# A hybrid SSD, attention and PEER layer on one core: expert slots grouped singly from head 3 on, with the gates one dot behind

## The chip, the cores and the metric

The kernel runs on one core of one Trainium2 chip. The metric is the device time of one execution in microseconds (us). Engine names are those of the profile: PE is TensorE, PEld its weight loads, DVE VectorE, ACT ScalarE, POOL GpSimd, SP SyncE.

## The reference, cut to what matters

One decoder layer works on 512 positions of width 1024 in float32. First comes a mixer with attention and state-space heads; it is not touched here. Then comes a PEER channel mixer, which has 8 heads. For each position and head, a search over two sets of 128 keys picks 16 of 16,384 experts and gives each a gate. Each expert has a row `expert_down` and a row `expert_up`, both of width 1024:

```
idx   = top 16 of the 256 sums of two top-16 lists          (8 heads x 16 = 128 slots a position)
gates = softmax(top_s)
u     = expert_down[idx]
pre   = einsum('bthkd,btd->bthk', u, xn)                    (a dot over 1024)
act   = gelu(pre) * gates
out   = einsum('bthk,bthkd->btd', act, expert_up[idx])
```

## The kernel before, in words

The 512 positions are four tiles of 128, one position a partition. A tile has 8 heads of 16 slots, so the program has 32 heads (`q` = 0 to 31, `NQ`) and 512 slots (`s`, `NS`). For each slot GpSimd issues one indirect DMA (`gather`, L398): each partition receives the row of its own expert, down and up halves side by side, 2048 floats or 8 KB. A slot is thus 128 x 8 KB = 1,048,576 bytes. The rows land in a ring of ten buffers (`RING_E`, `rows`), and `gather(s)` waits until slot `s - 10` is done with its buffer.

Every engine has its own program, written out by hand; semaphores tie them together, and each engine runs its list strictly in order. For one group of slots (`s0`, `n_slots`):

- VectorE, `dots` (L994): for each slot it waits for the row (`row0` to `row9`), multiplies the down half by the tile `xn2` and sums it into one column of `pre`. Each dot is two instructions, the product and a read of the accumulator.
- ScalarE, `group`: it waits for the group's dots, applies Gelu to the group's columns (L581), waits for the gates (`act_ready`), and writes for each slot a diagonal matrix of the gated values (`diag`, L592).
- VectorE, `gates` (L1006): it waits for the Gelu and multiplies it by the gate, in one instruction for the group's columns. For the first group of a head a reciprocal of the softmax's sum stands ahead (L1004).
- TensorE, `expert` (L1409): for each slot two matmuls of the diagonal with the halves of the up row, which add into two PSUM banks for the tile. The second of them frees the row's buffer (`row_free`), for which `gather(s + 10)` waits.

The list `GROUPS` says how the 16 slots of a head are cut into groups: `[1, 1, 2, 4, 4, 4]` in head 0, `[4] * 4` in heads 1 to 30, `[2] * 6 + [1] * 4` in head 31. For heads 0 to 2 the four engines' programs name their groups one by one, and the out projection of the mixer is worked in between; VectorE itself adds every fourth slot there. From head 3 (`OUT_HEADS`) on all four have a loop over `GROUPS[q]`, and the search for the heads that follow is placed in it by `done`, the number of the head's slots so far: the sums of the search (`search_sums`, L959 to L967) at 4, its indices at 8, the first half of the search at 16 on VectorE, query matmuls at 8 and 12 on TensorE, the copies of their results and the exponentials of the gates at 12 and 16 on ScalarE. Once for each tile, at `done` 12 of its first head, VectorE finishes the tile before (`finish`), and SP stores it in two pieces of 256 KB. After head 31 come `final_squares` on ScalarE and `finish` on VectorE for the last tile.

Of the kernel before, what the change touches and what calls it, by code (L numbers as in the profile page):

```python
# [37 lines left out]
PH, NK, TOPK = 8, 128, 16  # L38
SLOTS = PH * TOPK
NS = 4 * SLOTS  # L40
NQ = 4 * PH
# [15 lines left out]
OUT_HEADS = 3  # L57
# [24 lines left out]

GROUPS = []
for _q in range(NQ):
    _sizes = [1, 1, 2, 4, 4, 4] if _q == 0 else [4] * 4 if _q < NQ - 1 else [2] * 6 + [1] * 4
    GROUPS.append([(_q * TOPK + sum(_sizes[:i]), _n) for i, _n in enumerate(_sizes)])
N_BEFORE = {s0: i for i, (s0, _) in enumerate(itertools.chain(*GROUPS))}
GROUP_OF = [i for i, (_, _n) in enumerate(itertools.chain(*GROUPS)) for _ in range(_n)]
# [2 lines left out]
def layer(nc, x, x_t, w_in_blocks, w_vd, norm_mix, conv_w, conv_b, dt_bias, a_log, d_skip, ssd_norm_w, sinks, w_out,  # L91
          rel_bias, bucket_line, norm_ffn, w_query, keys1_t, keys2_t, experts_du, norm_final, out):
    line_dram = nc.dram_tensor("line_scratch", (P, HEADS * LW), F32, kind="Internal").ap()
    with ExitStack() as ctx:
# [618 lines left out]
        def _(dve):  # L713
# [285 lines left out]
            def gates(s0, n_slots):  # L999
                q = s0 // TOPK  # L1000
                part = slice(s0 % 16, s0 % 16 + n_slots)
                if s0 % TOPK == 0:
                    dve.wait_ge(sem("gate_exp"), q + 1)
                    go(v.reciprocal(gsum[:, q % 2, 1:2], gsum[:, q % 2, 0:1]))  # L1004
                dve.wait_ge(sem("gelu"), N_BEFORE[s0] + 1)
                v.scalar_tensor_tensor(actv[:, part], gel[:, part], gsum[:, q % 2, 1:2], eg[:, q % 2, part],  # L1006
                                       ALU.mult, ALU.mult).then_inc(sem("act_ready"), 1)
# [120 lines left out]
            for q in range(OUT_HEADS, NQ):  # L1128
                t, r = divmod(q, PH)
                for s0, n_slots in GROUPS[q]:  # L1130
                    dots(s0, n_slots)
                    gates(s0, n_slots)
                    done = s0 + n_slots - q * TOPK
                    if q == OUT_HEADS and done == 4:
                        add_projection(NT - 1, 1)
                    if done == 4 and q + 1 < NQ:
                        search_sums(q + 1)
                    if done == 8 and q + 1 < NQ:
                        search_indices(q + 1)
                    if done == 12 and r == 0 and t:  # L1140
                        finish(t - 1)
                    if done == 16 and q + 2 < NQ:
                        search_halves(q + 2)
                    if done == 12:
                        if r == 4 and t + 1 < NT:
                            if t == 0:
                                dve.wait_ge(sem("wffn_in"), 32)
                            norm_ffn_tile(t + 1, w_ffn)
# [483 lines left out]
```

## Time and profile before

| | |
|---|---|
| device time, median of 3 runs | 1529.84 us (1529.44 to 1531.49) |
| profiled execution: span from first to last instruction | 1530.6 us |
| PE busy | 1321.5 us (86%), 4368 matmuls and 4368 weight loads |
| DVE busy | 1063.5 us (69%), 2627 instructions |
| ACT busy | 387.3 us (25%), 1044 instructions |
| POOL busy | 653.6 us (43%), 541 instructions |
| queue of the gathers (q0) | 536.90 MB, 85.1% of 16 DMA engines' span |
| TensorE's granted clock, mean | 0.962 |

For the profiled execution the profile gives its span alone, and no device time apart from it; the span lies 0.8 us over the median and inside the range of the runs. Busy shares are averages over stages with different limits: up to about 205 us the mixer runs and the DMA is used little, and from there on rows are gathered until 1520 us. A PE that is shown busy need not be the limit, since the ends of its matmuls are modelled.

### The profile page before, as it was taken

How to read it: one execution, taken by the hardware profiler on the slowest of the kernel's cores; microseconds unless marked ns; L12 is line 12 of the kernel's file. 1: busy time of each engine (PE TensorE's matmuls, PEld its weight loads, DVE VectorE, ACT ScalarE, POOL GpSimd, SP SyncE). 2: the span in 40 equal slices, each digit the busy share in tenths (PEclk: the TensorE clock that was granted, in tenths of full speed). 3: DMA queues.
4: the chain of work that ended last, by engine and by line, in shares of the span. 5: the costliest groups of instructions: out<-in, count | busy, mean ns of one | idle time of the engine just before them, and what ended most of it. 6: DMA issues, size and time to landing. Idle time of an engine off the chain costs nothing.

```text
span 1530.6 us, 13720 instructions
## 1 busy us (share of the span) xinstructions
PE 1321.5 (86%) x4368; PEld 687.8 (45%) x4368; DVE 1063.5 (69%) x2627; ACT 387.3 (25%) x1044; POOL 653.6 (43%) x541
## 2 busy tenths in 40 slices
PE   8999998898788788988888888888788878888887
PEld 5557974444343343444444444444343434444433
DVE  3646598875777777776767677777777776776664
ACT  2123462121122222222222222222122222222222
POOL 0001134534454454444554444544555545455542
PEclk9999999999999999999999999999999999999999
DMA  7640079999999999999999999999999999999996
GB/s 252 166 187 15 1 258 416 409 406 422 422 421 421 421 421 421 421 422 421 416 414 423 411 415 419 422 420 408 420 409 421 410 422 414 421 410 410 422 421 268
DMA packets 85357, 570.80 MB, mean 373 GB/s; under 512 B 10116, under 2 KB 12453, under 8 KB 18853
## 3 DMA queue, kind: packets, MB, share of 16 engines
q0 software_dynamic: 73728, 536.90, 85.1%
q1 hardware_dynamic: 11556, 33.03, 6.4%
q8 instruction: 34, 0.56, 0.1%
q14 instruction: 39, 0.31, 0.1%
HBM read 566.23 MB, written 3.67 MB: 372 GB/s over the span
## 4 chain that ended last, share of the span: by engine, by line
DMA 51%; PE 31%; DVE 10%; ACT 3%; issue 2%; POOL 1%; SPq 0%; DVEq 0%; POOLq 0%; ACTq 0%
DMA arena<-in_experts_du_dram,arena 50%; PE ps L1409 19%; PE ps L1177 5%; DVE arena L994 5%; PE ps L1348 2%; ACT arena L592 2%; DMA wide<-in_experts_du_dram,arena 1%; DVE arena L1006 1%; ACT arena L581 1%; ACT arena L444 1%; POOL arena L398 1%; PE ps L1164 1%; PE ps L1192 1%; PE ps L1200 0%; PE ps L1316 0%
## 5 line engine op out<-in xcount | busy, mean ns | idle before, releaser
L1409 PE MATMUL ps<-arena 128*128 128x512 f32 x1588 | 757.6, 625 | 119.6 <-ACT arena L592 119.4
L398 POOL DMA_INDIRECT arena<-in_experts_du_dram,arena x409 | 511.4, 1250 | 469.5 <-PE ps L1409 411.9
L1409 PEld LDWEIGHTS ps<-arena 128*128 128x128 f32 x1588 | 312.5, 201 | 529.1 <-issue 373.8
L994 DVE CUSTOM_DVE_ANT_0 arena<-arena,wide 128x1024 f32<-128x1024 f32 x204 | 246.8, 1224 | 117.3 <-DMA arena<-in_experts_du_dram,arena 116.7
L994 DVE CUSTOM_DVE_ANT_0 arena<-arena 128x1024 f32<-128x1024 f32 x205 | 247.9, 1224 | 106.9 <-DMA arena<-in_experts_du_dram,arena 106.1
L1409 PE MATMUL ps<-wide,arena 128*128 128x512 f32 x412 | 212.2, 640 | 71.4 <-ACT arena L592 71.1
L581 ACT ACTIVATE arena<-arena 128x4 f32<-128x4 f32 (+2 forms) x136 | 27.9, 205 | 904.5 <-DVE arena L994 904.5
L398 POOL DMA_INDIRECT wide<-in_experts_du_dram,arena x103 | 124.3, 1207 | 215.6 <-PE ps L1409 178.8
L592 ACT ACTIVATE arena<-ident,arena 128x128 f32<-128x128 f32 x500 | 160.9, 390 | 50.6 <-DVE arena L1006 50.3
L1409 PEld LDWEIGHTS ps<-wide,arena 128*128 128x128 f32 x412 | 77.5, 198 | 175.9 <-ACT arena L592 96.8
L1177 PE MATMUL ps<-arena 128*128 128x512 f32 x192 | 83.4, 593 | 0.0
L1383 PEld LDWEIGHTS ps<-arena,wide 128*128 128x128 f32 x640 | 74.4, 192 | 8.9 <-issue 8.9
L994 DVE CUSTOM_DVE_ANT_0 wide<-wide 128x1024 f32<-128x1024 f32 x52 | 63.6, 1224 | 20.1 <-DMA wide<-in_experts_du_dram,arena 19.6
L1383 PE MATMUL ps<-arena,wide 128*128 128x128 f32 x640 | 74.8, 275 | 0.0
L994 DVE CUSTOM_DVE_ANT_0 wide<-wide,arena 128x1024 f32<-128x1024 f32 x51 | 62.3, 1222 | 15.5 <-DMA wide<-in_experts_du_dram,arena 15.0
L444 ACT ACTIVATE arena<-ps 128x256 f32<-128x256 f32 (+1 forms) x109 | 49.0, 449 | 67.3 <-PE ps L1383 31.9
L1348 PE MATMUL ps<-wide,arena 128*128 128x512 f32 x128 | 56.9, 594 | 1.1 <-DVE h L915 1.1
L1006 DVE SCALAR_TENSOR_TENSOR arena<-arena 128x4 f32<-128x4 f32 (+2 forms) x136 | 30.3, 223 | 39.6 <-ACT arena L581 39.5
L1177 PEld LDWEIGHTS ps<-arena 128*128 128x128 f32 x192 | 36.1, 190 | 44.3 <-issue 44.2
L348 POOL TENSOR_TENSOR wide<-arena,hrow 128x512 f32<-128x512 f32 x4 | 4.7, 1168 | 116.9 <-ACT arena L444 116.8
L1383 PEld LDWEIGHTS ps<-arena 128*128 128x128 f32 x384 | 44.7, 192 | 6.0 <-issue 6.0
L941 DVE MAX8 arena<-arena 128x8 f32<-128x128 f32 x64 | 15.6, 285 | 43.6 <-ACT arena L444 43.5
(188 smaller groups left out, 988.5 us busy)
## 6 DMA issues: line engine op xcount, KB each, us to landing
arena<-in_w_in_blocks_dram SPq DMA_DIRECT2D x16, 512.0 KB, 9.6
arena<-in_experts_du_dram,arena POOLq DMA_INDIRECT x409, 13.6
wide<-in_w_query_dram SPq DMA_DIRECT2D x5, 1024.0 KB, 9.1
wide<-in_w_out_dram SPq DMA_DIRECT2D x1, 4096.0 KB, 17.8
h<-in_x_dram SPq DMA_DIRECT2D x4, 512.0 KB, 10.3
arena<-in_w_query_dram SPq DMA_DIRECT2D x2, 1024.0 KB, 6.6
wide<-in_experts_du_dram,arena POOLq DMA_INDIRECT x103, 12.9
arena<-in_x_t_dram SPq DMA_DIRECT2D x3, 512.0 KB, 7.5
```

The source lines that it names most:

```text
L398: gp.indirect_dma_start(rows[b], None, experts_du, bass.IndirectOffsetOnAxis(ap=idx[:, (q // PH) % 2, q % PH * TOPK + i:q % PH * TOPK + i ...
L444: link(act, nc.scalar.activation(o, i, func, **kw), name, n)
L581: nc.scalar.activation(gel[:, part], pre[:, part], ACT.Gelu).then_inc(sem("gelu"), 1)
L592: nc.scalar.activation(diag(s), ident[:], ACT.Copy, scale=actv[:, s % 16:s % 16 + 1]).then_inc(sem("diag"), 1)
L941: half_step(s_, v.max(pval[:, s_, 0:8], sc[s_]))
L994: v.tensor_tensor_reduce(down, down, xn2[s // SLOTS % 2], 1.0, 0.0, ALU.mult, ALU.add, pre[:, s % 16:s % 16 + 1]).then_inc(sem("dots"), 1)
L1006: v.scalar_tensor_tensor(actv[:, part], gel[:, part], gsum[:, q % 2, 1:2], eg[:, q % 2, part], ALU.mult, ALU.mult).then_inc(sem("act_ready ...
L1164: last = mm(ps[0][:, t * P:(t + 1) * P], ring[:, 0, k, :], xnT[:, t, k, :], start=(k == 0), stop=(k == KT - 1))
L1177: last = mm(bank[:].rearrange("p (t c) -> p t c", t=NT), ring[:, ring_slot(b), k, :], xnT[:, :, k, :], start=(k == 0), stop=(k == KT - 1))
L1348: ins = mm(ps[out_bank(c, b)][:], mixT[c][:, k, :], wo[:, k, b * 512:(b + 1) * 512], start=(k == 0), stop=(k == KT - 1), skip_group_check= ...
L1383: last = mm(ps[query_bank(q)][:, j * P:(j + 1) * P], w[:, k, j, :], xn2T[:, k, :], start=(k == 0), stop=(k == KT - 1))
L1409: last = mm(acc(t, b)[:], diag(s), up[:, b * 512:(b + 1) * 512], start=(s % SLOTS == 0), stop=False, skip_group_check=True)
```

## The change

In heads 3 to 31 each slot becomes a group of its own, on all four engines, since all loop over `GROUPS[q]`. On VectorE the gates of slot `s` are written behind the dot of slot `s + 1`, and those of a head's last slot directly behind its dot. `done` now takes every value from 1 to 16, so the search, the query and the finishing stay at the same numbers of slots. Heads 0 to 2 are as before. GpSimd's and SP's programs are unchanged.

```diff
-    _sizes = [1, 1, 2, 4, 4, 4] if _q == 0 else [4] * 4 if _q < NQ - 1 else [2] * 6 + [1] * 4
+    _sizes = [1, 1, 2, 4, 4, 4] if _q == 0 else [4] * 4 if _q < OUT_HEADS else [1] * TOPK
...
                 for s0, n_slots in GROUPS[q]:
                     dots(s0, n_slots)
-                    gates(s0, n_slots)
+                    if s0 % TOPK:
+                        gates(s0 - 1, 1)
+                    if s0 % TOPK == TOPK - 1:
+                        gates(s0, 1)
                     done = s0 + n_slots - q * TOPK
```

The groups of heads 3 to 30 grow from 4 to 16 in each of 28 heads, those of head 31 from 10 to 16: 28 x 12 + 6 = 342 more groups. VectorE gets 342 more gate instructions and ScalarE 342 more Gelus.

VectorE, before, the fourth slot of a steady head and what follows (ISA is the dot and its accumulator read, `row8` the row's semaphore):

```order
L994 ISA arena<-arena,wide 128x1024 [waits row7]
L994 ISA arena 128x1
L1004 RECIPROCAL arena<-arena 128x1 [waits gate_exp]
L1006 SCALAR_TENSOR_TENSOR arena<-arena 128x4 [waits gelu,dve_step]
L959 TENSOR_TENSOR arena<-arena 128x256
L962 MAX arena<-arena 128x8 [waits dve_step]
```

VectorE, after, from the second slot of such a head to the fifth (three of the seven instructions of the sums, L959 to L967):

```order
L1004 RECIPROCAL arena<-arena 128x1 [waits gate_exp]
L1006 SCALAR_TENSOR_TENSOR arena<-arena 128x1 [waits gelu,dve_step]
L994 ISA arena<-arena 128x1024 [waits row8]
L994 ISA arena 128x1
L1006 SCALAR_TENSOR_TENSOR arena<-arena 128x1 [waits gelu]
L994 ISA arena<-arena 128x1024 [waits row9]
L994 ISA arena 128x1
L1006 SCALAR_TENSOR_TENSOR arena<-arena 128x1 [waits gelu]
L959 TENSOR_TENSOR arena<-arena 128x256
...
L967 TENSOR_SCALAR arena<-arena 128x16 [waits dve_step]
L994 ISA wide,arena<-wide,arena 128x1024 [waits row0]
L994 ISA arena 128x1
```

One gate instruction of four columns has become four of one column, each behind the next slot's dot; the fourth slot's gate now stands behind the sums of the search and the fifth slot's dot.

VectorE, the end of the program, before:

```order
L994 ISA arena<-arena,wide 128x1024 [waits row1]
L994 ISA arena 128x1
L1006 SCALAR_TENSOR_TENSOR arena<-arena 128x1 [waits gelu]
L1015 SCALAR_TENSOR_TENSOR ss<-ss 128x1 [waits root_ready,fin_sq]
L1017 RECIPROCAL ss<-ss 128x1 [waits fin_root,mean_sq]
```

and after:

```order
L994 ISA arena<-arena,wide 128x1024 [waits row1]
L994 ISA arena 128x1
L1006 SCALAR_TENSOR_TENSOR arena<-arena 128x1 [waits gelu] x2
L1015 SCALAR_TENSOR_TENSOR ss<-ss 128x1 [waits root_ready,fin_sq]
L1017 RECIPROCAL ss<-ss 128x1 [waits fin_root,mean_sq]
```

Behind the last dot now stand two gates, those of slots 510 and 511, instead of the one of slot 511.

ScalarE in a steady head, before:

```order
L581 ACTIVATE arena<-arena 128x4 [waits dots]
L592 ACTIVATE arena<-ident,arena 128x128 [waits row_free,act_ready]
L592 ACTIVATE arena<-ident,arena 128x128 [waits row_free] x3
L581 ACTIVATE arena<-arena 128x4 [waits dots]
L592 ACTIVATE arena<-ident,arena 128x128 [waits row_free,act_ready]
```

and after:

```order
L581 ACTIVATE arena<-arena 128x1 [waits dots]
L592 ACTIVATE arena<-ident,arena 128x128 [waits row_free,act_ready]
L581 ACTIVATE arena<-arena 128x1 [waits dots]
L592 ACTIVATE arena<-ident,arena 128x128 [waits row_free,act_ready]
L581 ACTIVATE arena<-arena 128x1 [waits dots]
L592 ACTIVATE arena<-ident,arena 128x128 [waits row_free,act_ready]
```

A Gelu now stands ahead of each diagonal, and each diagonal, not each fourth, waits for two semaphores.

## Rows read from the trace of the kernel before

**Rows 1.** The page: span, TensorE's busy time, GB/s in 40 slices.

```profile
span 1530.6 us, 13720 instructions
...
PE 1321.5 (86%) x4368; PEld 687.8 (45%) x4368; DVE 1063.5 (69%) x2627; ACT 387.3 (25%) x1044; POOL 653.6 (43%) x541
...
GB/s 252 166 187 15 1 258 416 409 406 422 422 421 421 421 421 421 421 422 421 416 414 423 411 415 419 422 420 408 420 409 421 410 422 414 421 410 410 422 421 268
```

**Rows 2.** DMA queues: packets, MB, share of 16 engines.

```profile
q0 software_dynamic: 73728, 536.90, 85.1%
...
q8 instruction: 34, 0.56, 0.1%
q14 instruction: 39, 0.31, 0.1%
```

**Rows 3.** The gathers (L398) from 350 to 1510 us.

```profile
  PE ps L1409: 537.9, 324
...
DMA to landing us min/median/max: 10.6/13.7/20.6
```

**Rows 4.** Windows: length, then PE, PEld, DVE, ACT, POOL busy (instructions), clock, DMA, GB/s.

```profile
350.00:1510.00 1160.00, 982.91 (x2853) 480.09 (x2852) 821.22 (x2062) 278.10 (x764) 570.80 (x456) 0.95 1.01 418
...
579.34:701.74 122.40, 103.45 (x303) 50.76 (x302) 88.50 (x226) 28.25 (x78) 59.98 (x48) 0.94 1.01 421
701.74:903.48 201.74, 172.48 (x514) 85.05 (x514) 144.88 (x366) 50.66 (x138) 101.57 (x80) 0.96 1.01 416
903.48:1096.68 193.20, 162.82 (x470) 79.23 (x469) 140.46 (x364) 46.64 (x127) 94.77 (x76) 0.95 1.01 418
1096.68:1436.20 339.52, 292.23 (x868) 145.07 (x869) 240.98 (x602) 83.83 (x229) 169.01 (x133) 0.94 1.01 415
...
1436.20:1530.60 94.40, 73.26 (x162) 30.46 (x160) 56.11 (x125) 21.68 (x64) 34.65 (x29) 0.96 0.87 359
```

**Rows 5.** Timeline, VectorE's dots: start, us, ..., [idle before <- what ended it].

```profile
579.35 1.23 DVE L994 CUSTOM_DVE_ANT_0 arena<-arena,wide 128x1024 f32<-128x1024 f32 x1 [2.21 <-DMA arena<-in_experts_du_dram,arena]
...
1432.74 1.23 DVE L994 CUSTOM_DVE_ANT_0 arena<-arena,wide 128x1024 f32<-128x1024 f32 x1 [0.75 <-DMA arena<-in_experts_du_dram,arena]
1436.20 1.23 DVE L994 CUSTOM_DVE_ANT_0 arena<-arena,wide 128x1024 f32<-128x1024 f32 x1 [2.23 <-DMA arena<-in_experts_du_dram,arena]
1438.69 1.23 DVE L994 CUSTOM_DVE_ANT_0 arena<-arena,wide 128x1024 f32<-128x1024 f32 x1 [1.25 <-DMA arena<-in_experts_du_dram,arena]
1441.17 1.23 DVE L994 CUSTOM_DVE_ANT_0 arena<-arena,wide 128x1024 f32<-128x1024 f32 x1 [1.25 <-DMA arena<-in_experts_du_dram,arena]
```

**Rows 6.** Groups by form, 340 to 1531 us: busy, mean ns | idle before.

```profile
L1006 DVE SCALAR_TENSOR_TENSOR arena<-arena 128x4 f32<-128x4 f32 x113 | 25.2, 223 | 32.7 <-ACT arena L581 32.7
...
L1006 DVE SCALAR_TENSOR_TENSOR arena<-arena 128x1 f32<-128x1 f32 x4 | 0.9, 220 | 1.1 <-ACT arena L581 1.1
```

**Rows 7.** Timeline of the end, from the last slot's dot on.

```profile
1520.73 1.23 DVE L994 CUSTOM_DVE_ANT_0 arena<-arena,wide 128x1024 f32<-128x1024 f32 x1 [0.73 <-DMA arena<-in_experts_du_dram,arena]
...
1522.00 0.20 ACT L581 ACTIVATE arena<-arena 128x1 f32<-128x1 f32 x1 [1.57 <-DVE arena L994]
1522.23 0.22 DVE L1006 SCALAR_TENSOR_TENSOR arena<-arena 128x1 f32<-128x1 f32 x1 [0.27 <-ACT arena L581]
...
1522.49 0.40 ACT L592 ACTIVATE arena<-ident,arena 128x128 f32<-128x128 f32 x1 [0.29 <-PE ps L1409]
...
1522.94 1.98 PE L1409 MATMUL ps<-arena 128*128 128x512 f32 x4 [0.48 <-ACT arena L592]
...
1525.02 0.60 ACT L444 ACTIVATE wide<-ps 128x512 f32<-128x512 f32 x1
```

**Rows 8.** Timeline, TensorE in the last head; four matmul records a slot.

```profile
1483.17 6.69 PE L1409 MATMUL ps<-arena 128*128 128x512 f32 x8 [2.81 <-ACT arena L592]
...
1491.42 8.75 PE L1409 MATMUL ps<-arena 128*128 128x512 f32 x20
```

**Rows 9.** Windows, the granted clock around the first of these; columns as in rows 4.

```profile
1480.00:1490.00 10.00, 7.19 (x10) 2.90 (x10) 5.45 (x11) 2.38 (x8) 2.38 (x3) 0.66 1.02 423
```

## The prediction

> **What bounds the kernel now.** I read the page first, then windows of the gathering stage, then single dots, and at last the end.
>
> The page's row of GB/s shows two stages [rows 1]. From the seventh slice to the last but one the DMA moves 406 to 423 GB/s; only the time before that has room. A slot is 1,048,576 bytes, and at 421.5 GB/s that takes 2.49 us. The reader is to see this number in the dots: from 1436.20 to 1441.17 us each dot starts when its row lands, after 1.25 us of idle that a DMA ended, and two steps make 4.97 us, 2.485 us each [rows 5]. In this stage VectorE is busy 821 of 1160 us and the DMA's share is 1.01 [rows 4]. So the rows' transfers are the limit, if nobody holds up their issue. GpSimd does wait 537.9 us for TensorE to free buffers [rows 3]. That looks like a limit, but a gather is issued at least 10.6 us, more than four rows, ahead of its landing; the wait only sets how long the queue in front of the DMA is. So an earlier release lengthens the queue and does not raise the rate.
>
> Some rows are late. The dot at 1436.20 comes 3.46 us after the one before it, 0.97 us more than usual, and the rows that follow keep the usual step: the lost time is not made up [rows 5]. Five dots in the stage show this plainly, an idle of 2.2 us where 1.25 is the rule, the first at 579.35, the last at 1436.20; others are masked because VectorE was busy. What makes them late is read from the windows between four of these and the last [rows 4]. With 48, 80, 76 and 134 slots (POOL's count; in the last window one gather more landed than was issued), and 2.485 us a slot, the lengths are over by 3.12, 2.94, 4.34 and 6.53 us. The first, third and fourth hold a tile's store, 0.52 MB or 1.25 us at 421 GB/s. Without those 1.87, 2.94, 3.09 and 5.28 us are left, 13.2 us in all: 2, 3, 3 and 5 late rows of 0.97 us make 12.6. VectorE issued 226, 366, 364 and 602 instructions in these windows, 120 for each late row.
>
> This number gives the cause. Queue q8 carried 34 packets and 0.56 MB of instructions, 16 KB each [rows 2]; TensorE's 8736 instructions [rows 1] would need 64 bytes each for that. Queue q14 carried 39 packets of 8 KB, 128 instructions at 64 bytes. VectorE's 120 counted ones and a few waits, which the profile doesn't count, make 128; ScalarE's 572 in the four windows would make 4.5 packets and a few more with its waits, GpSimd's 337 under 3. So I read a late row as one packet of VectorE's own program, taken in through a DMA engine that has rows queued; as each row is cut over 16 engines, it is complete only with the slowest.
>
> **The change, part by part.** *More instructions.* VectorE gets 342 more gate instructions; each waits for one semaphore, so no waits of their own are added. 342 / 128 is 2.67 packets. Behind the last late row 125 counted instructions are left [rows 4], about 1.04 packets at 120, and none was late there; 2.67 more make 3.7, so three more packets, and two at the least. At 0.97 us: **+2.9 us** (1.9 to 2.9).
>
> *The gates' own time.* A gate of four columns takes 223 ns, of one 220 ns [rows 6]: 342 x 0.22 = 75 us more on VectorE. This lies beside the transfers: 821 + 75 = 896 of 1160 us. Against it stand 32.7 us of waits for the Gelu, which now has a whole dot of time. With that cover gone, it would cost up to 75 us. ScalarE gets 342 Gelus of 0.20 us [rows 7], 68 us beside 278 [rows 4], and hides them likewise.
>
> *Earlier and later release.* With groups of four, a first slot's row waits for three more rows, 7.5 us; now each waits for one, 2.5 us, except where a search stands between (the fourth, eighth, sixteenth slot). GpSimd issues earlier on average. The removable lateness is what the late rows leave of 13.2 us, 0.6 us, and twice that for the stage with its other stretches as a limit. I take **-0.5 us** (0 to -1.2).
>
> *TensorE, slot by slot.* At the high clock a slot takes 8.75 / 5 = 1.75 us [rows 8], under 2.485. [...] Now a slot leaves idle gaps of some 0.7 us, and gaps of 0.29 and 0.48 us in front of slots 510 and 511 left it fast (1.98 us for four records) [rows 7]. So I count nothing, and 1.6 us at the end as an upper bound.
>
> *The end.* The last dot starts as its row lands, at 1520.73, and lasts 1.23 us [rows 7]. Before, slot 510's expert ran while row 511 was on its way. Now its gate stands behind dot 511: gate to 1522.18, diagonal 0.04 us later and 0.40 us long, to 1522.62, TensorE at 1522.67; 1.75 us later, at 1524.42, it can begin slot 511. ScalarE is ready by then: its Gelu of 511 can only start behind diagonal 510, and Gelu, gate and diagonal, 0.94 us as in the rows, end at 1523.6. Before, slot 511's matmuls began at 1522.94, so TensorE ends 1.48 us later, and with it the last square, which started at 1525.02, and all behind it: **+1.5 us**. If only ScalarE's chain counted, it would be 0.6 us; with TensorE at the low clock 1.5 + 1.6 = 3.1.
>
> The sum is 2.9 - 0.5 + 1.5 = +3.9 us on a span of 1530.6; the same step on the median of 1529.84 gives **1533.7 us**, 0.25% slower. Its own range, from the bounds, is +1.3 (1.9 - 1.2 + 0.6) to +6.0 (2.9 + 0 + 3.1), 1531.1 to 1535.8. About 0.2%, 3.1 us, is what a measurement can tell from no change.
>
> **The rivals.** *The packets cost nothing* (0.14): the late rows have another cause, tied to time and not to VectorE's instructions. Then -0.5 + 1.5 = +1.0, 1530.8 us, no change that can be told. For it: instructions and time run in step in one trace, 1.5 to 1.6 late rows per 100 us in each window. Against it: the packet size that fits. [...]
>
> *Faster: the queue's length counts after all* (0.09). GB/s falls to between 408 and 416 in ten of the last 21 slices [rows 1]; the mean is 418 [rows 4]. If these were rows issued late and all became 421.5, 1160 x (1 - 418 / 421.5) = 9.6 us would come back, with the end -8.1: 1521.7 us. Against it: the windows' lengths are spent on late rows and stores, to within 0.6 us; faster engines that run dry while the slowest works would show the same dips.
>
> *ScalarE's packets count too* (0.08). It gets 342 Gelus, and 342 diagonals more that wait twice; with the second wait as an instruction of its own this makes 684 / 128 = 5.3 packets. On the same DMA engine that is 5.2 us more, 1538.9 us. Against it: window 701.74 to 903.48 has 138 of ScalarE's counted instructions, over one packet, and its 2.94 us are spent on three.
>
> *Slower: buffers held too long* (0.07). VectorE's order puts gate 4 behind the search's sums, and the first Gelu after the exponentials of the gates behind two changes of ScalarE's table. If release fell so far back that a lead of 10.6 us was used up, rows would be issued too late; a quarter of a step lost in each head, 0.62 us, would be 28 x 0.62 = 17 us, with the rest 1551 us. It decides only if a buffer is held over 10 us longer than now.
>
> **How the numbers follow.** The sum's own case has 0.62. Of it I give 0.44 to over 0.2% slower, as its middle is at 0.25%, and 0.18 to within. So slower is 0.44 + 0.08 + 0.07 = 0.59, within 0.2% 0.18 + 0.14 = 0.32, faster 0.09. The range from 1530.0 to 1539.0 takes in the sum's case, the first rival and ScalarE's packets, 0.84.
>
> **What would show it.** In the trace of the changed kernel: dots that wait 2.2 us at the DMA, or windows over 2.485 us a slot, at one late row per 120 of VectorE's now denser instructions, about every 57 us instead of 66; GpSimd's waits for TensorE smaller and a longer time from issue to landing, with no higher rate; q14 with 47 packets (39, three of VectorE's, five of ScalarE's); VectorE's idle behind L581 nearly gone; at the end two gates and two experts behind the last dot, and 1.5 us more from that dot to the last store. I would be wrong if the step between landing rows fell below 2.485 us, if late rows were as many as before, or if dots began to wait for rows that were issued less than 10 us earlier.

## The result, and the profile after

The changed kernel takes 1534.22 us, median of 6 runs (1533.52 to 1536.02); the kernel before, run beside it, 1529.99 us (1529.39 to 1531.49, 6 runs). The ratio is 1.0024, 95% interval 1.0014 to 1.0033, which is 3.7 us more (2.1 to 5.0). The medians differ by 4.2 us; 3.9 were forecast.

The profiled execution of the changed kernel took 1533.52 us, with a span of 1531.8. The page after, with the lines that answer to [rows 1, 2]:

```profile
span 1531.8 us, 14746 instructions
...
PE 1331.2 (87%) x4368; PEld 680.7 (44%) x4368; DVE 1101.3 (72%) x2969; ACT 447.7 (29%) x1386; POOL 627.1 (41%) x541
...
GB/s 255 191 172 1 1 287 407 415 407 422 421 421 421 422 421 421 422 421 420 420 417 421 415 422 421 419 417 412 414 404 416 395 422 420 422 420 418 420 421 222
...
q0 software_dynamic: 73728, 536.90, 84.8%
...
q8 instruction: 34, 0.56, 0.1%
q14 instruction: 46, 0.38, 0.1%
```

VectorE has 342 instructions more than before and ScalarE 342 more; q14 grew from 39 packets to 46, q8 not at all. The spans of the two profiled executions differ by only 1.2 us, less than the medians, because they differ already ahead of the change. One place can be compared in both: the dot of slot 47, the last of head 2, up to where both programs are alike. In the timeline of the kernel before it is this row:

```profile
338.07 1.23 DVE L994 CUSTOM_DVE_ANT_0 arena<-arena 128x1024 f32<-128x1024 f32 x1 [1.25 <-DMA arena<-in_experts_du_dram,arena]
```

In the timeline of the changed kernel these are the dots of slots 47 and 63, and a late row with what stands ahead of it:

```profile
334.83 1.23 DVE L994 CUSTOM_DVE_ANT_0 arena<-arena 128x1024 f32<-128x1024 f32 x1 [0.40 <-DMA arena<-in_experts_du_dram,arena]
...
385.63 1.23 DVE L994 CUSTOM_DVE_ANT_0 arena<-arena 128x1024 f32<-128x1024 f32 x1 [1.12 <-DMA arena<-in_experts_du_dram,arena]
...
825.24 1.23 DVE L994 CUSTOM_DVE_ANT_0 arena<-arena,wide 128x1024 f32<-128x1024 f32 x1 [1.12 <-DMA arena<-in_experts_du_dram,arena]
...
827.99 0.22 DVE L1006 SCALAR_TENSOR_TENSOR arena<-arena 128x1 f32<-128x1 f32 x1 [1.52 <-ACT arena L581]
828.69 1.22 DVE L994 CUSTOM_DVE_ANT_0 arena<-arena,wide 128x1024 f32<-128x1024 f32 x1 [0.48 <-DMA arena<-in_experts_du_dram,arena]
```

This execution had a start of 3.24 us in hand at slot 47 (334.83 against 338.07), before any instruction of the change ran. From there to the last dot (1520.60 below, 1520.73 in [rows 7]) the changed kernel takes 1185.77 us and the one before 1182.66: **3.1 us more**. This is one execution against one, and some of its closeness to the forecast is luck: only 1.0 us of it falls between slots 63 and 479, where 312 of the 342 instructions stand, and 1.3 us falls in the 16 slots before, where the kernel with less search (below), alike up to there, differs from the kernel before as much. The size of the change is taken from the medians. The dots at 825.24 and 828.69 are 3.45 us apart, 0.97 over the usual step, as at the late rows of before [rows 5]. Here the dot shows a wait of only 0.48 us: the gate of the slot before stands in the gap and takes the other part of the idle time for itself (1.52 us). Late rows of this kernel are to be looked for in the distance of the dots, not in the idle time ahead of them.

The windows after. The first answers to the first of [rows 4]; the three others each begin and end at a late row and hold no store:

```profile
350.00:1510.00 1160.00, 990.58 (x2846) 473.22 (x2844) 859.12 (x2401) 337.22 (x1100) 543.60 (x454) 0.95 1.01 418
659.28:828.69 169.41, 148.99 (x432) 71.88 (x431) 126.00 (x352) 53.20 (x167) 81.16 (x67) 0.94 1.01 420
1115.86:1171.42 55.56, 47.15 (x134) 22.19 (x132) 43.44 (x129) 15.75 (x52) 27.68 (x24) 0.97 1.01 416
1349.82:1471.01 121.19, 103.85 (x278) 48.09 (x277) 89.39 (x249) 34.63 (x114) 58.68 (x48) 0.93 1.01 420
```

These three hold 67, 22 and 48 slots, counted by their dots (in the second GpSimd issued two gathers more). At 2.485 us a slot they are 2.9, 0.9 and 1.9 us too long: 3, 1 and 2 late rows of 0.97. VectorE's 352 + 129 + 249 counted instructions make 122 for each of the six; 346.16 us make 57.7 us for each. The rate stayed at 418 GB/s.

The gathers after, from 350 to 1510 us, to be held against [rows 3]:

```profile
  PE ps L1412: 550.6, 366
...
DMA to landing us min/median/max: 10.5/16.6/22.3
```

A row is now issued 16.6 us ahead of its landing at the median, 2.9 us earlier than before, and nothing comes faster for it.

The groups by form after, from 340 to 1531 us, which answer to [rows 6]:

```profile
L1006 DVE SCALAR_TENSOR_TENSOR arena<-arena 128x1 f32<-128x1 f32 x464 | 100.1, 216 | 71.8 <-ACT arena L581 70.8
...
L592 ACT ACTIVATE arena<-ident,arena 128x128 f32<-128x128 f32 x464 | 186.3, 401 | 727.5 <-DVE arena L1006 726.3 <-PE ps L1412 1.2
...
L581 ACT ACTIVATE arena<-arena 128x1 f32<-128x1 f32 x464 | 87.5, 189 | 111.4 <-DVE arena L994 110.9
```

And the timeline of the end, to be held against [rows 7]:

```profile
1520.60 1.22 DVE L994 CUSTOM_DVE_ANT_0 arena<-arena,wide 128x1024 f32<-128x1024 f32 x1 [1.09 <-DMA arena<-in_experts_du_dram,arena]
...
1521.75 0.21 DVE L1006 SCALAR_TENSOR_TENSOR arena<-arena 128x1 f32<-128x1 f32 x1
1522.00 0.40 ACT L592 ACTIVATE arena<-ident,arena 128x128 f32<-128x128 f32 x1 [1.96 <-DVE arena L1006]
1522.31 0.19 ACT L581 ACTIVATE arena<-arena 128x1 f32<-128x1 f32 x1
...
1522.46 1.98 PE L1412 MATMUL ps<-wide,arena 128*128 128x512 f32 x4 [0.47 <-ACT arena L592]
1522.53 0.22 DVE L1006 SCALAR_TENSOR_TENSOR arena<-arena 128x1 f32<-128x1 f32 x1 [0.56 <-ACT arena L581]
1522.78 0.40 ACT L592 ACTIVATE arena<-ident,arena 128x128 f32<-128x128 f32 x1 [0.29 <-DVE arena L1006]
...
1524.28 1.88 PE L1412 MATMUL ps<-arena 128*128 128x512 f32 x4
...
1526.25 0.60 ACT L444 ACTIVATE wide<-ps 128x512 f32<-128x512 f32 x1 [0.23 <-PE ps L1412]
```

Behind the last dot stand two gates, two diagonals and two experts. From the start of that dot to the matmuls of slot 511 it is 3.68 us (2.21 before), to the last square 5.65 (4.29 before): **1.4 us more**. With the 3.1 us from slot 47 on this is 4.5, of which the earlier start of this execution hides 3.2 in the span. Such a start is no gain of the change: in the six kernels with ten buffers, all alike up to there, slot 47 comes between 334.8 and 339.3 us.

### The profile page after: what moved, and what is told of

The parts are those of the page before. It is cut to its first block, busy times and chain, and to the rows that moved or that the text cites. A ratio compares the mean times of both kernels' runs of the same rounds, so it can differ in the third digit from the quotient of the medians.

```text
span 1531.8 us, 14746 instructions
## 1 busy us (share of the span) xinstructions
PE 1331.2 (87%) x4368; PEld 680.7 (44%) x4368; DVE 1101.3 (72%) x2969; ACT 447.7 (29%) x1386; POOL 627.1 (41%) x541
## 3 DMA queue, kind: packets, MB, share of 16 engines
q0 software_dynamic: 73728, 536.90, 84.8%
## 4 chain that ended last, share of the span: by engine, by line
DMA 41%; PE 36%; DVE 15%; ACT 4%; issue 3%; POOL 1%; SPq 0%; DVEq 0%; POOLq 0%; ACTq 0%
DMA arena<-in_experts_du_dram,arena 35%; PE ps L1412 20%; DMA wide<-in_experts_du_dram,arena 6%; PE ps L1180 5%; DVE arena L994 5%; PE ps L1386 3%; PE ps L1351 3%; DVE wide L994 1%; ACT arena L592 1%; ACT arena L444 1%; DVE arena L1006 1%; DVE arena L974 1%; DVE arena L976 1%; DVE arena L977 1%; ACT L581 1%
## 5 line engine op out<-in xcount | busy, mean ns | idle before, releaser
L1412 PE MATMUL ps<-arena 128*128 128x512 f32 x1588 | 766.2, 625 | 142.6 <-ACT arena L592 141.6
L398 POOL DMA_INDIRECT arena<-in_experts_du_dram,arena x409 | 479.7, 1173 | 506.4 <-PE ps L1412 444.0
L1412 PEld LDWEIGHTS ps<-arena 128*128 128x128 f32 x1588 | 301.9, 197 | 564.9 <-issue 307.8
L592 ACT ACTIVATE arena<-ident,arena 128x128 f32<-128x128 f32 x500 | 198.3, 401 | 740.3 <-DVE arena L1006 739.1
L398 POOL DMA_INDIRECT wide<-in_experts_du_dram,arena x103 | 129.4, 1256 | 205.8 <-PE ps L1412 163.0
L1006 DVE SCALAR_TENSOR_TENSOR arena<-arena 128x1 f32<-128x1 f32 (+1 forms) x478 | 103.3, 216 | 76.0 <-ACT arena L581 74.9
L581 ACT ACTIVATE arena<-arena 128x1 f32<-128x1 f32 (+1 forms) x478 | 90.4, 189 | 176.4 <-DVE arena L994 175.9
L1386 PEld LDWEIGHTS ps<-arena,wide 128*128 128x128 f32 x640 | 79.5, 202 | 13.5 <-issue 13.5
L1180 PE MATMUL ps<-arena 128*128 128x512 f32 x192 | 83.4, 593 | 0.0
L1386 PE MATMUL ps<-arena,wide 128*128 128x128 f32 x640 | 78.5, 283 | 0.0
L994 DVE CUSTOM_DVE_ANT_0 wide<-wide 128x1024 f32<-128x1024 f32 x52 | 63.7, 1224 | 16.1 <-DMA wide<-in_experts_du_dram,arena 15.6
L994 DVE CUSTOM_DVE_ANT_0 wide<-wide,arena 128x1024 f32<-128x1024 f32 x51 | 62.3, 1222 | 14.2 <-DMA wide<-in_experts_du_dram,arena 13.6
L1180 PEld LDWEIGHTS ps<-arena 128*128 128x128 f32 x192 | 36.1, 190 | 44.3 <-issue 44.2
L1386 PEld LDWEIGHTS ps<-arena 128*128 128x128 f32 x384 | 45.4, 194 | 6.5 <-issue 6.5
L1386 PE MATMUL ps<-arena 128*128 128x128 f32 x384 | 45.5, 277 | 0.6 <-ACT arena L444 0.6
## 6 DMA issues: line engine op xcount, KB each, us to landing
wide<-in_experts_du_dram,arena POOLq DMA_INDIRECT x103, 16.2
```

Of the source, the lines that this page charges most:

```text
L398: gp.indirect_dma_start(rows[b], None, experts_du, bass.IndirectOffsetOnAxis(ap=idx[:, (q // PH) % 2, q % PH * TOPK + i:q % PH * TOPK + i ...
L581: nc.scalar.activation(gel[:, part], pre[:, part], ACT.Gelu).then_inc(sem("gelu"), 1)
L592: nc.scalar.activation(diag(s), ident[:], ACT.Copy, scale=actv[:, s % 16:s % 16 + 1]).then_inc(sem("diag"), 1)
L994: v.tensor_tensor_reduce(down, down, xn2[s // SLOTS % 2], 1.0, 0.0, ALU.mult, ALU.add, pre[:, s % 16:s % 16 + 1]).then_inc(sem("dots"), 1)
L1180: last = mm(bank[:].rearrange("p (t c) -> p t c", t=NT), ring[:, ring_slot(b), k, :], xnT[:, :, k, :], start=(k == 0), stop=(k == KT - 1))
L1386: last = mm(ps[query_bank(q)][:, j * P:(j + 1) * P], w[:, k, j, :], xn2T[:, k, :], start=(k == 0), stop=(k == KT - 1))
```

## The experiments

Two questions are asked. Is it the number of VectorE's instructions that costs time, and how much for each? And what did the earlier release of the buffers bring, if no time?

In every kernel the ratio is to the kernel before on the same chip (1531.3 us, 27 runs, for the first four; 1531.24 us, 7 runs, and 1531.02 us, 9 runs, for those with fewer buffers).

### A gate directly behind its own dot

The changed kernel, without the delay by one dot; there are as many instructions as in it.

```diff
-                    if s0 % TOPK:
-                        gates(s0 - 1, 1)
-                    if s0 % TOPK == TOPK - 1:
-                        gates(s0, 1)
+                    gates(s0, 1)
```

> Slots grouped singly as in the changed kernel, but each slot's gates directly behind its own dot. Theory (VectorE's instruction packets delay rows): the 342 extra gates are still there, so three more late rows, and the end is that of the kernel before; +2.9 us against the kernel before (ratio 1.0019), VectorE idle behind the Gelu for 464 x 0.3 us without effect. Rival (the gates' place behind the next dot is what costs): back at the kernel before, ratio 1.000.

Measured: 1533.75 us (9 runs), ratio 1.0019 (1.0009 to 1.0028), 2.9 us more (1.4 to 4.3). The end in its timeline:

```profile
1521.80 1.23 DVE L994 CUSTOM_DVE_ANT_0 arena<-arena,wide 128x1024 f32<-128x1024 f32 x1 [0.73 <-DMA arena<-in_experts_du_dram,arena]
...
1523.31 0.22 DVE L1006 SCALAR_TENSOR_TENSOR arena<-arena 128x1 f32<-128x1 f32 x1 [0.27 <-ACT arena L581]
...
1524.02 1.98 PE L1409 MATMUL ps<-arena 128*128 128x512 f32 x4 [0.47 <-ACT arena L592]
...
1526.10 0.60 ACT L444 ACTIVATE wide<-ps 128x512 f32<-128x512 f32 x1
```

The matmuls of slot 511 start 2.22 us behind the last dot, the last square 4.30 us: the end is that of before again, and what is left of the loss is that of the stage. The rival, 1.000, lies outside the interval. The two terms are told apart by the traces of the end; the times alone, 1.0024 and 1.0019, can't tell 1.4 us. The gates in the groups by form, from 340 to 1531 us:

```profile
L1006 DVE SCALAR_TENSOR_TENSOR arena<-arena 128x1 f32<-128x1 f32 x464 | 101.8, 219 | 160.1 <-ACT arena L581 160.0
```

VectorE waits 160 us for the Gelus here, against 70.8 with the delay, and the kernel is no longer for it: the wait that the delay is there to avoid is hidden.

### More instructions on VectorE

The kernel before, with eight memsets of one column, which nobody reads, behind the gates of every group in heads 3 to 30: 896 instructions.

```diff
                     gates(s0, n_slots)
+                    if q < NQ - 1:
+                        for i in range(8):
+                            j = (2 * s0 + i) % 24
+                            v.memset(sm[:, 9 + j // 8, j % 8:j % 8 + 1], 0.0)
```

> The kernel before with 896 memsets of one unused column on VectorE, eight behind each group's gates in heads 3 to 30; nothing else is changed. Theory: 896 / 128 = 7 more packets at 0.97 us, +6.8 us (ratio 1.0044), late rows in the trace at one per 120 of VectorE's counted instructions. Rival (late rows are tied to time, VectorE has room): 0, ratio 1.000.

Measured: 1539.4 us (6 runs), ratio 1.0047 (1.0035 to 1.0059), 7.2 us more (5.4 to 9.0). The memsets in the groups by form:

```profile
L1136 DVE MEMSET sm<- 128x1 f32 x896 | 19.1, 59 | 0.8 <-issue 0.6
```

896 instructions of 59 ns keep VectorE busy for 19 us, on an engine that sits idle for some 340 of 1160 us [rows 4], and make the kernel 7.2 us longer. Their time can't be the cost.

### More instructions on ScalarE

The same number on ScalarE instead, behind `group`.

```diff
                     group(s0, n_slots)
+                    if q < NQ - 1:
+                        for i in range(8):
+                            j = 2 * (s0 % TOPK) + i
+                            nc.scalar.activation(sm[:, j // 8, j % 8:j % 8 + 1], ones[:, 0:1], ACT.Copy)
```

> The kernel before with 896 copies of one unused column on ScalarE, eight behind each group's diagonals in heads 3 to 30. Theory (VectorE's packets alone delay rows, ScalarE's are taken in through another DMA engine, which has slack): within 1 us of the kernel before, though q14 carries 7 packets more. Rival (every engine's packets delay rows): +6.8 us, ratio 1.0044.

Measured: 1531.21 us (11 runs), ratio 0.9996 (0.9987 to 1.0004). The copies in the groups by form:

```profile
L696 ACT ACTIVATE sm<-ones 128x1 f32<-128x1 f32 x896 | 93.9, 187 | 0.0
```

They add 94 us of work to ScalarE, and q14 has 45 packets, as many as with the memsets (45 too). The interval is -2.0 to +0.6 us, so ScalarE's instructions cost nothing that can be told here; the rival that counted them, +6.8 us, falls. What its packets hold up in place of a row's last piece is measured below, behind the table of late rows.

### Fewer instructions on VectorE

The kernel before, without part of the search in heads 5 to 31: 15 instructions of VectorE fewer in each of 27 heads, 405 in all.

```diff
-                for s_ in range(2):
+                for s_ in range(2 if q < OUT_HEADS + 2 else 0):
                     half_wait(s_)
                     half_step(s_, v.match_replace(sc[s_], pval[:, s_, 0:8], sc[s_], LOWEST))
...
-                go(v.match_replace(sums, tval[:, 0:8], sums, LOWEST))
-                go(v.max(tval[:, 8:16], sums))
-                go(v.max_index(tpos[:, 8:16], tval[:, 8:16], sums))
+                if q < OUT_HEADS + 2:
+                    go(v.match_replace(sums, tval[:, 0:8], sums, LOWEST))
+                    go(v.max(tval[:, 8:16], sums))
+                    go(v.max_index(tpos[:, 8:16], tval[:, 8:16], sums))
```

> The kernel before with part of the search left out for heads 5 to 31: the second eight of each top 16 are not searched, earlier heads' values stand in their place. VectorE has 15 instructions less in each of 27 heads, 405 in all. Theory: 3.2 packets fewer, -3.1 us (ratio 0.998). Rival (late rows are tied to time): 0, ratio 1.000.

Measured: 1528.26 us (11 runs), ratio 0.9981 (0.9972 to 0.9990), 2.9 us less (4.3 to 1.5); q14 has 35 packets. Since earlier heads' values stand in, other rows are gathered than before, though as many bytes (536.90 MB); what that alone does to the time was not tried. The window from 450 to 1450 us, of the kernel before:

```profile
450.00:1450.00 1000.00, 851.74 (x2520) 420.44 (x2520) 715.25 (x1811) 243.38 (x666) 496.65 (x396) 0.95 1.01 418
```

of the kernel with the memsets:

```profile
450.00:1450.00 1000.00, 850.86 (x2510) 419.45 (x2508) 725.21 (x2585) 242.51 (x664) 494.21 (x394) 0.95 1.01 415
```

and of this one:

```profile
450.00:1450.00 1000.00, 851.78 (x2524) 420.15 (x2522) 655.32 (x1451) 243.73 (x669) 464.30 (x398) 0.96 1.01 420
```

The third number of busy time is VectorE's, with its instructions behind it: 1811, 2585 and 1451 of them in a thousand microseconds, and 418, 415 and 420 GB/s. All that the changed kernel and the four experiments did stands in one table. The column "by the count" is 0.97 us for every 128 instructions; the last is the time from the dot of slot 47 to that of slot 511, less the 1182.66 us of before.

| kernel | VectorE's instructions | VectorE's busy time (page) | by the count | by the ratio | slot 47 to 511 |
|---|---|---|---|---|---|
| changed | +342 | +37.8 us | +2.6 us, and the end | +3.7 us | +3.1 us |
| gates at once | +342 | +70.9 us | +2.6 us | +2.9 us | +2.5 us |
| 896 memsets | +896 | +15.6 us | +6.8 us | +7.2 us | +6.3 us |
| 896 copies, ScalarE | 0 | -0.3 us | 0 | -0.6 us | +0.4 us |
| less search | -405 | -69.8 us | -3.1 us | -2.9 us | -3.6 us |

The time goes with the count in both directions, at 0.92 to 1.09 us for 128 instructions by the ratios (the intervals leave 0.5 to 1.6), and not with the busy time: 16 us more of it cost 7.2 us, and 71 us more cost 2.9. The last column is of one execution each and lies up to 0.9 us from the ratios.

The traces also hold the start of each packet of q14, and 16 landings for each row, one for each piece of it, which none of the views above prints. They show what makes a row late. Counted from 500 to 1500 us, where a late row is one whose last piece lands over 3.3 us after that of the row before:

| kernel | VectorE's instructions | packets of q14 | late rows |
|---|---|---|---|
| before | 1793 | 25 | 14 |
| changed | 2085 | 33 | 17 |
| gates at once | 2085 | 33 | 17 |
| 896 memsets | 2571 | 31 | 21 |
| 896 copies, ScalarE | 1792 | 31 | 15 |
| less search | 1438 | 22 | 11 |

Of these 95 late rows 94 land 1.5 to 3.6 us after a packet of q14 started; the other one, in the kernel with less search, lands at 593.26 us, 8.8 us after a tile's store was issued. In the kernel before, the last piece of a row lands 3.4 us behind its fifteenth in the median, 4.7 us at most. At each of the 94 late rows this distance grows, by 0.75 to 1.45 us, 0.96 in the median: what comes late is the one piece that is last anyway. Other packets have no late row behind them: 11 of 25 in the kernel before, 16 of 31 with the copies.

Counting shows whose program a packet holds and for how many instructions. The traces also have records of the waits and other steps that the page doesn't count, and that no view prints. All records of an engine, and the packets of 8192 bytes in q14 (the kernel before has one more, of 184 bytes):

| kernel | VectorE | ScalarE | GpSimd | packets |
|---|---|---|---|---|
| before | 2873 | 1367 | 600 | 38 |
| changed | 3215 | 2051 | 600 | 46 |
| gates at once | 3215 | 2051 | 600 | 46 |
| 896 memsets | 3769 | 1367 | 600 | 45 |
| 896 copies, ScalarE | 2873 | 2263 | 600 | 45 |
| less search | 2468 | 1367 | 600 | 35 |

896 more records bring seven packets more, on VectorE as on ScalarE: 128 records and 8192 / 128 = 64 bytes for each. 342 and 684 more bring eight (1026 / 128 = 8.0), 405 fewer take three away (3.2). Each of the 342 new gates is one record; each of the 342 new groups on ScalarE is two, its Gelu and a second wait. q8 has 34 packets of 16,384 bytes in all six kernels. In the kernel before TensorE starts 256.8 instructions in the mean from one of them to the next (185 to 308), while the time between them runs from 13.0 to 60.9 us: 16,384 / 256.8 is 63.8 bytes, and q8's packets are TensorE's.

q14's packets from 350 us on are sorted by these counts into three series, so that each engine's steps come nearest to 128 records and a late row has VectorE's packet ahead of it. From 500 to 1500 us there are then 97 packets of VectorE in the six kernels, 128.5 of its records apart in the mean (109 to 148), 54 of ScalarE, 128.1 apart (120 to 136), and 24 of GpSimd, 125.6 apart (120 to 134). The 94 late rows stand behind 94 of VectorE's 97. Without any sorting: VectorE's records in this stretch, divided by 128, are 14.8, 17.1, 17.1, 20.9, 14.8 and 12.0 in the order of the table, beside 14, 17, 17, 21, 15 and 11 late rows; ScalarE's are 6.7, 11.2, 11.2, 6.6, 12.8 and 6.7.

The pieces show what the other packets do. Each row is 128 packets of 8192 bytes and 16 of 4 bytes, and each of the latter ends 0.26 to 1.08 us ahead of one of the 16 landings (kernel before). From 500 to 1500 us 16.2 packets are under way there in the mean, and the page counts 16 DMA engines, with a share of 1.01 in this stretch: a piece is read here as what one of them moves. In the kernel with the copies ScalarE's packets start at 564.31, 645.67 and 727.06 us, 136 and 130 of its records apart. Around the third, a piece that landed 4.4 us ahead of the last (row at 726.65 us) lands 3.75 us ahead of it (row at 734.11 us); the other pieces keep their places within 0.02 us, and the rows come every 2.48 to 2.49 us. Around VectorE's packet at 767.44 us the last piece falls 0.95 us further behind all others, and the rows are 3.43 us apart. At six of ScalarE's twelve packets in this stretch one piece can be followed alone: it lands 2.9 to 5.4 us ahead of the last, and comes 0.63 to 0.87 us later. So ScalarE's packets hold up another piece than VectorE's, one that has time in hand.

### Ten buffers, or fewer

What the earlier release is worth can only be seen where buffers are short. `RING_E` is the one edit, in the kernel before and in the changed one.

```diff
-RING_E = 10
+RING_E = 8
```

The kernel before with eight:

> The kernel before with a ring of 8 row buffers instead of 10, the same work. The time from issue to landing was 10.6 us at the least and 13.7 in the median; two buffers less take 2 x 2.485 = 5.0 us of it, leaving 5.6 and 8.7. Theory (the queue's length counts only when it runs out): the least that any gather needed in the stage's beginning was near 5 us, so within 2 us of the kernel before, ratio 1.000 to 1.002. Rival (every microsecond of earlier issue counts): at least 0.5% slower.

Measured: 1613.3 us (4 runs), ratio 1.0526 (1.0497 to 1.0555): the theory fails, and the rival's sign holds. A gather's time from issue to landing, 10.6 us at least with ten buffers [rows 3], is no reserve of that size. Two views of the trace between 450 and 1450 us show why. GpSimd's waits (in all, times, longest):

```profile
POOL wide L398 <- PE ps L1409: 379.8, 93, 8.9
POOL arena L398 <- PE ps L1409: 129.9, 192, 2.3
```

The gathers from issue to landing:

```profile
DMA to landing us min/median/max: 5.9/9.2/13.7
```

And a stretch of GpSimd's timeline:

```profile
1000.93 0.94 POOL L398 DMA_INDIRECT arena<-in_experts_du_dram,arena  x1 [0.71 <-PE ps L1409]
1010.75 0.94 POOL L398 DMA_INDIRECT wide<-in_experts_du_dram,arena  x1 [8.89 <-PE ps L1409]
1012.17 1.61 POOL L398 DMA_INDIRECT arena<-in_experts_du_dram,arena  x1 [0.48 <-PE ps L1409]
1014.09 0.94 POOL L398 DMA_INDIRECT arena<-in_experts_du_dram,arena  x1 [0.30 <-issue]
1015.61 0.94 POOL L398 DMA_INDIRECT arena<-in_experts_du_dram,arena  x1 [0.58 <-PE ps L1409]
```

Buffers come free by fours, with a group. GpSimd waits for the first of a group (here always a buffer in `wide`), up to 8.9 us and 380 us in all in 93 waits, and issues the three others close behind. A row takes 5.9 us at the least on its way, so the first of a group that is issued after such a wait comes late, and the rate falls to 398 GB/s in this stretch, from 418. This is the reading that fits; no run tries it apart from the number of buffers.

Both kernels with seven, the kernel before first:

> The kernel before with a ring of 7 row buffers. 7.5 us less of lead leave 3.1 us at the least and 6.2 in the median, so rows begin to come late in each group of four: slower by 2 to 8%, with GpSimd's wait for TensorE as large as before and dots that wait longer for rows.

> The changed kernel with a ring of 7 row buffers. Its gathers are issued 16.6 us ahead in the median; 7.5 us less leave 9.1. Theory (the change does release rows earlier, which ten buffers hide): within 0.5% of the changed kernel with ten buffers, and faster than the kernel before with seven by over 1.5%. Rival (the release is no earlier in effect): as slow as the kernel before with seven.

Measured: 1832.38 us, ratio 1.1964 (1.1927 to 1.2002), and 1620.57 us, ratio 1.0607 (1.0553 to 1.0660), 4 runs each. Both expectations were far too low (2 to 8%, and within 0.5% of ten buffers); yet at seven buffers the changed order is 212 us faster than the order before, as the theory had it in sign. TensorE's mean granted clock is lower in the order before as well, 0.88 from 450 to 1450 us against 0.95 in the changed order; how much of the loss is that was not separated.

Nine in both, and eight in the changed kernel:

> The kernel before with a ring of 9 row buffers. Eight buffers cost 5.3% and seven 19.6%, so the lead is used up in bursts long before its median is. Theory (the earlier release of the changed kernel is real, and ten buffers hide it): nine buffers cost the kernel before 0.5 to 2%.

> The changed kernel with a ring of 9 row buffers. Theory: its rows are released some 3 us earlier, more than one buffer's 2.485 us, so nine serve it as ten serve the kernel before: within 0.3% of the changed kernel with ten, ratio 1.002 to 1.006 against the kernel before, and faster than the kernel before with nine. Rival (ten buffers are short for it as well): over 1% slower than with ten.

> The changed kernel with a ring of 8 row buffers. Theory: as the kernel before with nine, 0.5 to 2% over the changed kernel with ten. Rival: as the kernel before with eight, ratio 1.05.

Measured, 5 runs each: 1538.16 us, ratio 1.0048 (1.0034 to 1.0061), for the order before with nine; 1542.79 us, 1.0076 (1.0062 to 1.0090), for the changed order with nine; 1562.21 us, 1.0201 (1.0187 to 1.0215), for the changed order with eight. For the changed kernel with nine the expectation failed: it is slower than the order before with nine, not faster, and 0.5% over itself with ten, where 0.3% was the bound. With eight it is 1.8% over itself with ten, inside the range that was named, but for another reason than the theory's; so is the 0.5% of the order before with nine. For these losses are not in the steady stage. The dots of slots 63 and 479 are easily found, since a search (L941) stands behind each. In the timeline of the changed kernel with eight buffers:

```profile
363.50 1.23 DVE L994 CUSTOM_DVE_ANT_0 arena<-arena 128x1024 f32<-128x1024 f32 x1 [1.26 <-DMA arena<-in_experts_du_dram,arena]
417.83 1.22 DVE L994 CUSTOM_DVE_ANT_0 arena<-arena 128x1024 f32<-128x1024 f32 x1 [0.75 <-DMA arena<-in_experts_du_dram,arena]
...
1472.93 1.23 DVE L994 CUSTOM_DVE_ANT_0 arena<-arena,wide 128x1024 f32<-128x1024 f32 x1 [0.72 <-DMA arena<-in_experts_du_dram,arena]
```

These are slots 47, 63 and 479: 363.50 is 28.7 us behind the same dot with ten buffers, and from 417.83 to 1472.93 it is 1055.1 us. The same places in all eight traces:

| buffers | dot of slot 47, before | changed | slots 63 to 479, before | changed |
|---|---|---|---|---|
| 10 | 338.1 us | 334.8 us | 1053.6 us | 1054.6 us |
| 9 | 344.1 us | 343.6 us | 1053.5 us | 1055.1 us |
| 8 | 361.2 us | 363.5 us | 1106.5 us | 1055.1 us |
| 7 | 387.6 us | 388.8 us | 1283.0 us | 1082.6 us |

The two columns on the left are nearly alike row by row: heads 0 to 2, which the change doesn't touch, lose as buffers get fewer. The two on the right hold the stage with the change. The order before keeps its rate with nine and loses it with eight; the changed order keeps it with eight and loses some with seven. So the earlier release is real, and worth one buffer, as far as whole buffers can tell. With ten it is worth no time.

## Why the prediction was right, by its steps

**What bounds the kernel.** Right. The changed kernel releases earlier and issues 2.9 us further ahead, at the same 418 GB/s. With the gates at once the lead is longer still (18.5 us in the median from 450 to 1450 us, 13.6 before), at 419 GB/s. The late rows that the prediction worked out of the four windows, 2, 3, 3 and 5, are those that the landings of the pieces show.

**More instructions, +2.9 us.** Right, and shown on its own: +2.9 us with the gates at once (1.4 to 4.3), where the end is that of before. That the median meets the forecast to a tenth is luck. The two counterparts, 896 more and 405 fewer, land within 0.4 us of 0.97 us for 128. From 500 to 1500 us there are three late rows more than before, as forecast; in the windows of the changed trace one comes once in 122 counted instructions and every 57.7 us, where 120 and 57 were forecast. q14 has 46 packets, 47 were forecast; of the 39 before one is of 184 bytes, not of 8 KB as the prediction read it, so the eight that were forecast came.

The first rival, packets that cost nothing, forecast 1530.8 us, 3.4 us too low; ScalarE's copies agree with it (0.9996), VectorE's memsets don't (1.0047).

What the prediction only read out of packet sizes, that a packet of 8 KB delays a row, the landings show: 94 of 95 late rows stand 1.5 to 3.6 us behind a packet's start, and their number goes with VectorE's instructions. That such a packet is 128 instructions of 64 bytes, which was an estimate from q8's bytes and TensorE's instructions, the counts show: 896 records for seven packets in two kernels, 256.8 for one of q8's 16,384 bytes. ScalarE's copies bring six packets more in that stretch and one late row more. In the kernel before the other 15 pieces of a row land at least 3.4 us ahead of the last in the median, so a packet that holds up one of those can stay hidden. ScalarE's packets do just this, at the six that can be followed, on pieces 2.9 to 5.4 us ahead of the last. The records name neither the engine whose program a packet holds nor the DMA engine that moves it; the first is told here by the counts, the second by the place of the piece alone.

**The gates' own time, hidden.** Right on the whole: with the gates at once VectorE is busy 71 us more (75 were forecast), and 2.9 us come of it. But one thing expected of the trace was wrong. VectorE's idle behind L581 was to be nearly gone and rose from 32.7 us to 70.8. The waits from 350 to 1510 us of the changed kernel show how:

```profile
DVE arena L1006 <- ACT arena L581: 70.2, 62, 2.7
```

Most of the 464 gates don't wait at all now, but 62 do, some two in a head, up to 2.7 us. In 28 heads it is the gate of the 13th slot, 50.1 us in all: its Gelu stands on ScalarE behind the exponentials and two loads of a table, 1.28 us each. Another 28 are the gates of a head's last slot, 0.56 us each, 15.7 us: they stand directly behind their own dot and have no delay. VectorE's spare time hides these waits as it hid the shorter ones.

**Earlier release, -0.5 us.** Too small to be told apart: with it the forecast of the stage was 2.4 us, without it 2.9; the traces, of one execution each, gave 3.1 (changed) and 2.5 (gates at once). No run shows a gain of 0.5 us. That it is not large is shown by the ring: the order before loses nothing at nine buffers, so at ten no row was late for want of a buffer. GpSimd's waits for TensorE were expected to get smaller and grew from 537.9 to 550.6 us. In a stage set by the transfers GpSimd has the same time for every row, whatever it is released by; its own busy time fell by 27 us, and the rest is wait. An earlier release shows in the time from issue to landing, not in that sum.

**TensorE, nothing.** Right. Its clock has the same mean in the stage (0.95), and at the end, from 1520 to 1527 us at a granted clock of 1.00, four records take 1.98 and 1.88 us. The bound of 1.6 us, 6.69 / 2 = 3.35 us a slot in a stretch whose window has a mean clock of 0.66 [rows 8, 9] less 1.75, is shown by no run at the end; these two times stand in its place.

**The end, +1.5 us.** 1.4 by the traces. The matmuls of slot 511 begin 1.47 us later behind the last dot (1.48 by the working); standing directly behind those of slot 510 they then take 1.88 us instead of 1.98, which is the rest.

**The reserve: a reading that failed.** The rival of buffers held too long was to decide "only if a buffer is held over 10 us longer than now". The minimum from issue to landing, 10.6 us, was taken for a reserve. Taking two buffers away is two row times, 5.0 us, and it cost the order before 5.3%; one, 2.5 us, cost the stage nothing. So the reserve was between 2.5 and 5.0 us: a gather took 5.4 to 5.9 us at the least with seven and eight buffers, where the stage lost time, and that part of 10.6 is no slack. Nor does the minimum tell when the loss begins: with nine it is 5.6 us already (450 to 1450 us), and the stage lost nothing. The forecast stood all the same, as the change moves releases the other way. A change that releases some 5 us later would have been priced at nothing by this sentence.

## What to carry to other kernels

Here, with the DMA full (a share of 1.01), instructions on an engine with idle time were not free: each 128 of VectorE's cost 0.92 to 1.09 us whatever they took, and ScalarE's nothing that could be told (0.9996), so finer groups are to be counted in VectorE's instructions first. Finer release bought depth of the ring (1055.1 us with eight buffers, against 1106.5 by fours), not time with ten (1054.6 against 1053.6); how deep is enough was found by taking buffers away, not by reading the time from issue to landing. A step that is delayed by one iteration to hide a wait leaves one iteration more behind the last one, 1.4 us here, and is best not delayed there.

## What the runs showed of the hardware that was not expected

- 896 instructions of 59 ns, on an engine that was idle over a quarter of the time, made the kernel 7.2 us longer; 896 of 187 ns on ScalarE made it no longer, with the same growth of q14, from 39 packets to 45.
- A row of 1,048,576 bytes lands in 16 pieces, and in the full stage of the kernel before one of them came 3.4 us behind the fifteenth in the median. 94 late rows in six kernels came 1.5 to 3.6 us after an instruction packet of 8 KB had started, each with some 0.96 us more between the last piece and the others.
- From ten buffers to nine the steady stage lost nothing, to eight 5.0% (1053.6 to 1106.5 us), to seven 21.8% (1283.0 us): the loss sets in at once, and it depends on how buffers come free. One by one, eight gave 1055.1 us.
- An indirect gather of 1,048,576 bytes never landed sooner than 5.4 us after its issue in the stretch from 450 to 1450 us of any of these kernels.
